# Issuing the last block's three residual loads at the block's beginning

**Profiler page.** The page is one execution under the profiler, slowest core; times in us unless marked ns, Lnnn a source line. Parts: engine busy times, 40 slices in busy tenths (PEclk is TensorE's granted clock), DMA queues, the critical chain, the costliest instruction groups (busy, mean ns, idle before and its releaser), DMA issues.

```text
span 337.4 us, 5521 instructions; the slowest of 8 cores (332.9 to 337.4 us)
## 1 busy us (share of the span) xinstructions
PE 289.6 (86%) x1723; PEld 148.2 (44%) x1723; DVE 191.1 (57%) x355; ACT 114.4 (34%) x207; POOL 111.5 (33%) x164
## 2 busy tenths in 40 slices
PE   0345739999999999999999999999999999998840
PEld 0222314444444444444455454446555558764420
DVE  0351015445573554287878839478746657476881
ACT  2511014207452234313543156524224523321330
POOL 7493055213523531042326342313322131241210
PEclk9999958999999999999999999999999999999995
DMA  6999999999998984349335725115560012346223
GB/s 160 210 157 173 162 164 151 160 190 255 208 207 151 174 158 82 100 82 315 121 96 153 191 90 158 54 62 80 172 187 2 31 64 69 119 99 184 99 87 126
DMA packets 22992, 46.47 MB, mean 138 GB/s; under 512 B 10930, under 2 KB 11314, under 8 KB 21940
## 3 DMA queue, kind: packets, MB, share of 16 engines
q0 software_dynamic: 6624, 21.24, 35.5%
q1 hardware_dynamic: 16340, 24.89, 26.0%
HBM read 50.76 MB, written 8.85 MB: 177 GB/s over the span
## 4 chain that ended last, share of the span: by engine, by line
PE 59%; DMA 25%; DVE 5%; issue 4%; POOL 3%; DVEq 1%; ACT 1%; SPq 1%; POOLq 0%; ACTq 0%
PE pb L489 36%; PE pb L720 14%; DMA win_bf<-win_l 12%; DMA wada<-wada_l 10%; PE pb L608 7%; DMA xa<-x_s 2%; DVE ob L818 1%; PE pb L672 1%; POOL xa L317 1%; DMA hT<-xn 1%; DVE ob L736 1%; DVE ob L737 1%; DVE tmp L682 0%; PE pb L415 0%; POOL wh L355 0%
## 5 line engine op out<-in xcount | busy, mean ns | idle before, releaser
L489 PE MATMUL pb<-hT,win_bf 128*128 128x512 bf16 (+3 forms) x680 | 126.0, 342 | 1.6 <-DMA win_bf<-win_l 1.3
L489 PEld LDWEIGHTS pb<-hT,win_bf 128*128 128x128 bf16 x680 | 66.0, 98 | 57.9 <-issue 2.8
L720 PE MATMUL pb<-wout_bf,yT 128*128 128x512 bf16 (+1 forms) x256 | 58.1, 379 | 2.8 <-DVE tmp L663 1.3
L489 PE MATMUL pb<-hT,wh 128*128 128x512 bf16 (+3 forms) x280 | 55.9, 363 | 2.8 <-DVE hT L435 2.8
L565 POOL TENSOR_TENSOR yT<-tmp,tmp 128x512 bf16<-128x512 f32 (+3 forms) x20 | 23.3, 1164 | 61.4 <-DVE tmp L560 32.3
L489 PEld LDWEIGHTS pb<-hT,wh 128*128 128x128 bf16 x280 | 28.2, 101 | 29.3 <-issue 9.8
L546 DVE SCALAR_TENSOR_TENSOR tmp<-spad,pv,tmp 128x512 f32<-128x512 f32 (+2 forms) x40 | 27.0, 674 | 21.0 <-ACT tmp L537 13.8
L692 POOL TENSOR_TENSOR yT<-tmp,tmp 128x512 bf16<-128x512 f32 (+3 forms) x20 | 22.0, 1099 | 49.8 <-DVE tmp L682 24.7
L720 PEld LDWEIGHTS pb<-wout_bf,yT 128*128 128x128 bf16 (+1 forms) x256 | 23.9, 98 | 30.6 <-issue 3.7
L749 ACT ACTIVATE junk<-ob 128x1024 bf16<-128x1024 f32 (+1 forms) x16 | 16.9, 1053 | 40.3 <-DVE ob L739 40.3
L608 PE MATMUL pb<-wv_bf,hT 128*128 128x512 bf16 (+1 forms) x136 | 30.3, 379 | 0.0
(11 more groups left out here) (96 smaller groups left out, 255.0 us busy)
## 6 DMA issues: line engine op xcount, KB each, us to landing
y_p<-ob SPq DMA_DIRECT2D x15, 512.0 KB, 2.8
xc<-x_p SPq DMA_DIRECT2D x14, 512.0 KB, 6.5
wada<-wada_l POOLq DMA_DIRECT2D x6, 1024.0 KB, 34.7
xa<-x_p POOLq DMA_DIRECT2D x10, 512.0 KB, 38.4
win_bf<-win_l POOLq DMA_DIRECT2D x17, 256.0 KB, 41.7
xa<-x_p SPq DMA_DIRECT2D x8, 512.0 KB, 6.6
wout_bf<-wout_l POOLq DMA_DIRECT2D x2, 1024.0 KB, 59.4
wh<-winh_l POOLq DMA_DIRECT2D x4, 256.0 KB, 26.6
```

What stands on the lines that cost most here:

```text
L489: ii = pe.matmul(bk.t[:, 0:B.N], lhsT=wsl(m, k), rhs=hT[B.h][:, k, 0:B.N], start=(k == 0), stop=(k == 7))
L720: ii = pe.matmul(bk.t[R, :], lhsT=yT[B.y][:, k, ti * 128:ti * 128 + P], rhs=wout_bf[:, n, k, :], start=(k == 0), stop=(k == 7))
```

**Timings so far.**

- median of the runs: 337.69 us
- profiled execution, slowest core (core 3): 337.4 us span
- all cores in it: 332.9 to 337.4 us
- PE busy: 289.6 us (86%)
- DVE busy: 191.1 us (57%)
- DMA share of the chain that ended last: 25%

**Reference program.**

```python
h = rms_norm(x, g_norm) * (1 + scale) + shift         # scale, shift, gate from c @ w_ada
h_a, b_a, c_a, z_a, u_b, v_b, z_b = split(h @ w_in)   # D = 1024 -> 3584
y_a = b_a * dwconv3(c_a * h_a) * silu(z_a)            # conv group
y_b = u_b * chunk_spatial_mix(layer_norm(v_b)) * silu(z_b)
hp  = x + gate * (concat(y_a, y_b) @ w_out)           # the residual add
y   = rms_norm(hp, g_final)
```

**Change tried.** The three loads of the block ahead are issued at the beginning of the last block, before the two loads of the block's own tiles, and no longer after the third conv group. The other blocks are as before.

```diff
         if last:
+            first_c()
             for i in range(len(B.tiles)):
                 C_load(B, i, i)
         for j in range(4):
...
-            if j == 2 and b > 1:
+            if j == 2 and b > 1 and not last:
                 first_c()
```

**Forecast.** VectorE was taken to bound the tail. About 2.6 us off, some given back, left about 2.2 us on core 3; with core 0 then slowest, about 2 us off the kernel: 335.3 us, range 333.8 to 337.0 us.

**After the run.** Run time stayed within half a per cent, down by 0.29%.

The median went from 336.74 us (before, now over 18 runs) to 335.95 us (18 runs). The ratio is 0.9971 with a 95% interval of 0.9957 to 0.9984, that is 1.0 us less (0.5 to 1.4 us). The ratio leaves out runs in a slower state of the chip, as one of the 18 before with 387.06 us was; the means of the others are 336.90 and 335.94 us.

What follows compares the result with a forecast made beforehand.

Steps and rivals of the forecast that it cites:

- The forecast of the path: Kernel tail: VectorE sets the pace from 306.76 to 329 us; the first residual add's 2.76 us idle goes, about 2.6 us off.
- The part given back: Third tile's second multiply: the matmul then comes last, 4.95 us behind the second tile's against 4.57 us; about 2.2 us left.
- the wait of the slowest core: First output tile's residual add on core 3: VectorE idle 2.76 us for its load; core 0 stalls only 0.79 us.
- The way to be slower: Five loads in a row delay the third output tile's store or lengthen a buffer wait: tail about 1.5 us later, 339 us.
- the issue behind a store: First residual load, issued at 299.10 us behind a store, needs 6 to 8 us to land, so the add waits.

**Why the prediction was right in its mechanism and too large in its size.**

**What caused the gain.** The main cause is one wait: the residual add of the first output tile of the last block stood still on VectorE until its load had landed, by 1.4 to 2.8 us on the last core of four profiled executions, and all of VectorE's work up to the end was strung behind it. With the loads at the block's beginning no core waits, and the kernel takes 335.95 instead of 336.74 us (medians; ratio 0.9971, or 1.0 us less). With the three loads left out altogether the ratio is 0.9970, so nothing that can be measured of their cost is left. With the loads issued 4 us later than before, every core waited, by 2.6 to 4.6 us, and the kernel took 2.7 us more (ratio 1.0080).

**The forecast of the path was right.** It said that VectorE sets the pace in the tail, that the buffers are free early, and that the add's wait would go. On the core that it was read from (the slowest of the profiled execution), the stretch from the gate multiply to the last normalisation fell by 2.13 us, where 2.2 us were forecast.

**The part given back was right.** About 0.4 us was to return at the third tile, where the matmul comes last once VectorE is early: 4.95 us between two multiplies on a core without the wait, less 4.57 us on core 3 (315.59 - 311.02 us in its trace; the rows given with the forecast lack these two). A new wait of 0.28 us for the matmul stands there; on core 3 the stretch from the add to the end grew from 23.34 to 23.79 us.

**The term that was mis-sized is the wait of the slowest core.** The forecast took 2.76 us from one profiled execution, and 2 us for the kernel. The measured gain is 1.0 us (0.5 to 1.4). Four executions of the kernel before, profiled core by core, had the last core waiting 2.76, 2.67, 1.38 and 1.48 us; their spans were 337.4, 336.6, 334.2 and 335.7 us, while 19 timed ones averaged 335.2. The profile that the forecast rested on showed a long execution, and a long wait. Of a wait of 1.4 us, 0.17 us stays behind any multiply and 0.45 us returns, as in the stretch above, so about 0.8 us is left (an estimate from these numbers). The spans say the same: the slowest core's fell from 335.2 to 334.4 us on average over 19 executions before and 18 after (334.2 us in the eight without the loads that ran beside the 19). The span of the core that finished first stayed, at 331.6 and 331.7 us; it had hardly anything to win.

**A second slip in the sum hid the first.** The forecast took its 335.3 us from spans, 337.4 us less about 2. The time of an execution is longer than its longest span by 1.6 us (335.94 against 334.36 us on average after the change). As a time, 335.2 us of span is 336.8 us. The base was a span about 2 us too long, and it was given as a time, 1.6 us too short; the two errors nearly cancelled. That 335.3 us came within 0.7 us of the measured 335.95 us is luck.

**The way to be slower did not occur.** Five loads in a row were to delay the next store or a wait at the buffers. From the store ahead of them to the store behind, core 3 took 296.38 - 280.67 = 15.7 us, as it did in the kernel before (298.67 - 282.98), and the kernel without the loads was no faster.

**What made the load late was not the store alone.** The forecast put the wait down to the issue behind a store. With the first tile's load left in that place and only the other two moved early, the kernel also gained (ratio 0.9962, 0.9949 to 0.9976), and the add waited 0.39 us on one core and nowhere else. The load then landed after 5.2 us on that core and 3.9 to 4.2 us on the others. Before, on core 3, it had taken 7.6 us with the two others issued behind it. So the two loads that weren't needed yet belong to the cause. But they are not enough by themselves: in four executions of the kernel before they left behind the first load on every core, and on 15 of 32 it still landed after 3.9 to 4.8 us and nothing waited. The last section has the pattern; the mechanism stays open. The Trainium skill says in "DMA: Bandwidth & Descriptors", in the section "Queues, rings and completion order", that completion isn't first in, first out for an issuing engine. No run here shows that: in all 32 cases the first load landed ahead of the two others (on core 3 at 306.67, 307.93 and 309.18 us), so it was slow, but not overtaken.

**What to carry to other kernels.**

A wait read from one profiled execution is that execution's: before it is priced, hold the execution's length against the other times, and look at the same wait on all cores, since the gain is what the last core to finish loses, not what the longest wait shows. When a load comes late, look at what was issued beside it: taking two unneeded loads out of its company, on all cores, was worth as much as moving it itself. And a few load-issue lines can be moved far ahead where their buffers are already free; leaving the loads out is a quick bound on what that can bring.

**What was not expected of the hardware.**

Waits of the kernel before fell in a pattern over pairs of neighbouring cores (0 and 1, 2 and 3, and so on). In 15 of the 16 pairs of the four profiled executions, only one core of the pair waited for the first load, and it was always the one whose store, ahead of the loads, left later, each core's time counted from the start of its own span (the traces don't tell how far the starts lie apart). In the first profile cores 0, 3, 4 and 7 waited, with stores at 298.95, 298.67, 297.91 and 297.93 us, beside 297.01, 297.63, 297.65 and 296.30 us on their partners. In the one pair in which both waited, the stores were 0.12 us apart (294.74 and 294.62 us). The changed kernel keeps the pattern, though nothing waits there any more: in each pair the first of the three loads landed after 4.5 to 4.7 us on one core, and after 6.2 to 7.5 us on the other, whose store ahead of the loads left later. A load may thus be slow because the neighbour's loads are under way. The Trainium skill says in "HBM Reference", in the section "Specifications (TRN2)", that the two cores of a pair share the bandwidth of their memory, which would fit; no run here had the partner idle, so the cause stays open.
